# One transformer kernel, one core: the order of work inside its first attention stage

## Chip, cores and metric

The kernel runs on one core of a Trainium2 chip. The metric is the device time of one execution in microseconds (us); lower is better. TensorE (PE in the rows; its weight loads are PEld), VectorE (DVE), ScalarE (ACT), GpSimd (POOL) and SyncE (SP) each work through their own list of instructions and meet at semaphores.

## What is computed

Three transformer layers in fp32 over one sequence of 512 tokens and 1024 features. The mixer of the first one, cut to its attention:

```python
# four differential heads, two softmaxes each, causal, blocks of 128 queries
s = einsum('bhmqd,bhmkd->bhmqk', q, k) * scale
p = softmax(where(kpos <= qpos, s, NEG_INF))
a = p[:, :, 0] - lam * p[:, :, 1]
o_diff = rms_norm(a @ v, subln_g) * (1 - lambda_init)
# eight heads with three branches: compressed (31 keys), selected, window
o = gates[..., 0:1] * o_cmp + gates[..., 1:2] * o_sel + gates[..., 2:3] * o_win
return concatenate([o_diff, o], axis=-1) @ w_out
```

With 512 tokens all eight selected blocks and the whole window are in reach, so the selected and the window branch are causal attention over the tokens up to the query. The other layers have a gated short convolution, a stick-breaking attention and, in both, attention to a memory of 256 tokens. Each layer ends in a gated feed-forward part.

## The kernel before

Activations are kept transposed, features on the 128 partitions and tokens along the row. Weights stream through a ring of four units of 128x1024; ScalarE rounds a unit, GpSimd takes the rest, and TensorE multiplies three times for each block (L946 to L948). The program runs stage after stage: `gate_up`, `down`, the projections (`project`), attention, the output projection (`output`). All five engines have their own function for a stage, and the order of the calls there is the order in which that engine works.

The attention of the first mixer is the stage `attention("mix1")`. Its work is planned ahead in two tables, which every engine reads:

- A *quad* is a set of four members that share transposes and output. Quads 0 to 3 are the four differential heads (kind "diff"); the members of each are the four query tiles, with rows of 512, 384, 256 and 128 keys and two softmaxes each. After these come the four query tiles in the order 3, 0, 2, 1, each with six quads: selected, compressed, window for one half of the heads, and the same for the other. Their members are four heads. A row has (tile + 1) x 128 keys, or 31 for the compressed branch.
- An *event* is the step in which scores are made: one member of a differential quad (two score matrices), two members of another one (also two). So quads 0 to 3 are events 0 to 15, tile 3 is events 16 to 27, tile 0 events 28 to 39, tile 2 events 40 to 51 and tile 1 events 52 to 63.
- A *turn* is a key block of a quad that is transposed and multiplied with the values. `attention_events` says at which step it comes: the first half of a quad's blocks on one step, the second half on the next.

One event passes these engines:

1. TensorE: `scores` (L1220, L1197, with the mask by L1223, L1209 or L1206) into two of four PSUM banks. It waits for the exponentials two events back.
2. VectorE: `maximum` (L1666), the negated row maximum.
3. ScalarE: `exps` (L709), exponentials with their row sums into one of eight slots.
4. VectorE: `scale`, a reciprocal (L1674 or L1681) and the scaling (L1676 and L1677, or L1685), in place.

A turn goes on from there:

5. TensorE: `transposes` (L1238) into bank 4 or 5, when the four members are scaled.
6. ScalarE: `store` (L720) into one of the two buffers PT.
7. TensorE: `values` (L1255 or L1269) into the output bank 6 or 7.
8. VectorE: `take` (L1697) copies a finished output bank to SBUF.

`finish_heads(t)`, on ScalarE and VectorE, does the norm of the differential heads during quads 6 to 13 and splits finished tiles for the output projection into high and low part (L1440, L1739, L1749, L1751). `ssq` on TensorE (L1017) sums squares for it. `output("out1")` follows.

"mixA" and "mixB" are the memory attentions. They use the same tables, but run beside projections, event by event, in `mem_step` (TensorE, ScalarE) and in `mem_maxima` and `mem_scales` (VectorE).

Of the kernel before, what the change touches and what calls it, by code (L numbers as in the profile page):

```python
# [181 lines left out]
def attention_events(qs):  # L182

    events, turns = [], {}
    for t, x in enumerate(qs):
        ys = x["members"]
        groups = [[y] for y in ys] if x["kind"] == "diff" else [ys[0:2], ys[2:4]]
        for n, g in enumerate(groups):  # L190
            events.append(dict(t=t, members=g, first=n == 0, last=n == len(groups) - 1))
        half = (x["blocks"] + 1) // 2
        for b in range(x["blocks"]):
            turns.setdefault(len(events) + (b >= half) + (x["kind"] != "mem"), []).append((x, b))
    return events, turns


# [39 lines left out]
def program(nc, xT, memT, wstream, small, consts, constsb, out):  # L237
# [4 lines left out]
    with ctx:  # L242
# [268 lines left out]
        def _(act):  # L511
# [200 lines left out]
            def store(x, b):  # L712

                e = x["e"] + b
                act.wait_ge(tr_done, e + 1)
                if e >= 2:
                    act.wait_ge(pv_done, e - 1)
                kp = NCMP if x["kind"] == "cmp" else P
                c = b * P if x["kind"] == "diff" else 0
                act.activation(PT[0:kp, e % 2, c:S], PS[0:kp, 4 + e % 2, c:S],  # L720
                               ACT.Copy).then_inc(pt_ready, 1)
# [10 lines left out]
            def attention(part):  # L732
                events, turns = EVENTS[part]

                for k in range(len(events) + 3):
                    for x, b in turns.get(k, ()):
                        store(x, b)
                    if k < len(events):
                        for y in events[k]["members"]:
                            exps(y)  # L740
                        if part == "mix1" and events[k]["last"]:
                            finish_heads(events[k]["t"])
# [200 lines left out]
        def _(pe):  # L943
# [223 lines left out]
            def scores(part, ys):  # L1167
                y = ys[0]
                if part == "mix1" and y["s"] == 0:
                    pe.wait_ge(roped, 10)  # L1170
                if y["p"] == 4 * 4:
                    pe.wait_ge(roped, 14)
                    pe.wait_ge(cmp_taken, 2)
                if y["kind"] == "diff":
                    pair_scores(y)
                else:
                    two_scores(part, ys)
# [95 lines left out]
            def attention(part):  # L1273


                events, turns = EVENTS[part]
                for k in range(len(events) + 4):
                    if k < len(events):
                        scores(part, events[k]["members"])
                    for item in turns.get(k, ()):  # L1280
                        transposes(*item)
                    for item in turns.get(k - 1, ()):
                        values(part, *item)
                    if part == "mix1" and k < len(events) and events[k]["last"] and 1 <= events[k]["t"] - SUB_AT <= 4:
                        h = events[k]["t"] - SUB_AT - 1
                        pe.wait_ge(o_taken, 4)
                        if h:
                            pe.wait_ge(ln_done, NIDX["sub0"] + h)
                        ssq(f"sub{h}", 7)
# [123 lines left out]
        def _(dve):  # L1413
# [274 lines left out]
            def take(x):  # L1688
                dve.wait_ge(pv_done, x["e"] + x["blocks"])
                bank = PS[:, 6 + x["o"] % 2, :]  # L1690
                y = x["members"][0]
                if x["kind"] in ("diff", "mem"):
                    dst = W[:, y["chunk"], :]
                else:
                    dst = W[:, 4:8, y["tile"] * P:(y["tile"] + 1) * P]
                    bank = bank.rearrange("p (c s) -> p c s", c=4)
                dve.tensor_copy(dst, bank).then_inc(o_taken, 1)  # L1697
# [18 lines left out]
            def attention(part):  # L1716
                qs = ATT[part]
                events, turns = EVENTS[part]

                for k in range(len(events) + 1):  # L1720
                    if k < len(events):
                        for y in events[k]["members"]:
                            maximum(y)
                    if k:
                        for y in events[k - 1]["members"]:
                            scale(y)
                    if k < len(events) and events[k]["first"]:
                        t = events[k]["t"]
                        if t >= 3 and qs[t - 3]["end"]:
                            take(qs[t - 3])  # L1730
                        finish_heads(t)
                for x in qs[-3:]:
                    if x["end"]:
                        take(x)

# [244 lines left out]
```

## Time and profile before

| | |
|---|---|
| median of 3 runs | 2310.0 us (2309.7 to 2313.35) |
| the profiled execution | 2313.35 us |
| its span, first to last instruction | 2311.5 us |
| mean granted TensorE clock | 0.986 |
| busy: TensorE, VectorE, ScalarE, GpSimd | 2238.3, 961.0, 823.2, 976.2 us |
| the stage `attention("mix1")` | about 553.9 to 695.5 us of the span |

The profile is of one execution. "Idle before" is time in which an engine stood still ahead of an instruction, with the instruction that released it. A group's busy time is a sum over its instructions; matmuls are pipelined and their ends are modelled, so they overlap.

### The profile page before, as it was taken

Reading aid. Unit: us, or ns where it says so; the run is one execution under the profiler, and the core shown is the slowest. Engines: PE = TensorE matmul, PEld = TensorE weight load, DVE = VectorE, ACT = ScalarE, POOL = GpSimd, SP = SyncE. Lnnn points to the kernel's source line nnn. Section 1 sums busy time; section 2 is a strip of 40 time slices with the busy share of each in tenths; the row PEclk is TensorE's granted clock in tenths of the full one; section 3 lists DMA queues with packets and bytes.
Section 4 is the critical chain, followed back from the end, with each engine's and each line's share of the span. In section 5 each row is a group of like instructions: output and inputs, shape, how many; then the busy total and the mean of one; then the engine's idle time right before and its main releaser. Section 6 shows DMA issues by size and latency. Waiting matters only on the chain.

```text
span 2311.5 us, 28244 instructions
## 1 busy us (share of the span) xinstructions
PE 2238.3 (97%) x10366; PEld 1772.9 (77%) x10366; DVE 961.0 (42%) x1433; ACT 823.2 (36%) x1362; POOL 976.2 (42%) x435
## 2 busy tenths in 40 slices
PE   8999999999998999999999999999999889999997
PEld 6888887875446788888777888888877568888886
DVE  3211346356883411234675321134552653111345
ACT  4222335324873422223532422222342654222222
POOL 4444444553003544444453354444443434544442
PEclk9999999999999999999999999999999999999999
DMA  5222232332001222223232232232222002322221
GB/s 188 91 93 106 91 110 91 127 110 73 1 1 55 94 106 91 91 109 109 74 110 73 74 126 91 93 107 91 91 91 73 19 1 92 109 98 102 91 93 70
DMA packets 29800, 202.66 MB, mean 88 GB/s; under 512 B 3360, under 2 KB 4000, under 8 KB 6048
## 3 DMA queue, kind: packets, MB, share of 16 engines
q1 hardware_dynamic: 28800, 198.55, 24.3%
q10 hardware_dynamic: 928, 3.14, 0.4%
q8 instruction: 46, 0.75, 0.1%
q14 instruction: 26, 0.21, 0.0%
HBM read 198.54 MB, written 2.10 MB: 87 GB/s over the span
## 4 chain that ended last, share of the span: by engine, by line
PE 90%; DVE 6%; issue 1%; POOL 1%; ACT 1%; DVEq 0%; POOLq 0%; ACTq 0%
PE PS L946 27%; PE PS L948 27%; PE PS L947 27%; PE PS L1377 1%; PE PS L1238 1%; DVE NMAX L1666 1%; PE PS L1197 1%; PE PS L1269 1%; DVE ACC L1434 1%; PE PS L1361 1%; DVE TMP L1514 1%; PE PS L1389 1%; PE PS L1017 1%; POOL X L479 1%; DVE PB L1685 0%
## 5 line engine op out<-in xcount | busy, mean ns | idle before, releaser
L454 POOL TENSOR_TENSOR WL<-RAW,WH 128x1024 fp32r<-128x1024 f32 x368 | 910.1, 2477 | 1235.9 <-ACT WH L521 1235.9
L946 PE MATMUL PS<-XH,WH 128*128 128x512 f32 (+1 forms) x2200 | 866.1, 394 | 29.6 <-DVE XL L1426 20.2
L948 PE MATMUL PS<-XH,WL 128*128 128x512 f32 (+1 forms) x2200 | 853.4, 388 | 0.0
L947 PE MATMUL PS<-XL,WH 128*128 128x512 f32 (+1 forms) x2200 | 853.0, 388 | 0.0
L521 ACT ACTIVATE WH<-RAW 128x1024 fp32r<-128x1024 f32 x368 | 388.0, 1059 | 1261.2 <-PE PS L948 1217.4
L946 PEld LDWEIGHTS PS<-XH,WH 128*128 128x128 f32 x2200 | 415.6, 189 | 124.8 <-issue 27.2
L947 PEld LDWEIGHTS PS<-XL,WH 128*128 128x128 f32 x2200 | 415.7, 189 | 86.2 <-issue 4.1
L948 PEld LDWEIGHTS PS<-XH,WL 128*128 128x128 f32 x2200 | 415.4, 189 | 85.7
L946 PE MATMUL PS<-HH,WH 128*128 128x512 f32 x672 | 261.4, 389 | 0.0
L947 PE MATMUL PS<-HL,WH 128*128 128x512 f32 x672 | 261.4, 389 | 0.0
L948 PE MATMUL PS<-HH,WL 128*128 128x512 f32 x672 | 261.4, 389 | 0.0
L1457 DVE TENSOR_TENSOR Y<-RSTD,PS 128x512 f32<-128x512 f32 x88 | 60.4, 687 | 379.9 <-PE PS L948 379.9
L1481 DVE TENSOR_TENSOR HL<-WORK,HH 128x512 fp32r<-128x512 f32 x60 | 140.8, 2347 | 185.1 <-ACT HH L680 172.8
L1455 DVE TENSOR_TENSOR TMP<-RSTD,PS 128x512 f32<-128x512 f32 x88 | 60.5, 688 | 305.0 <-PE PS L948 294.0
L947 PEld LDWEIGHTS PS<-HL,WH 128*128 128x128 f32 x672 | 126.1, 188 | 26.3
L948 PEld LDWEIGHTS PS<-HH,WL 128*128 128x128 f32 x672 | 126.1, 188 | 26.2
L946 PEld LDWEIGHTS PS<-HH,WH 128*128 128x128 f32 x672 | 126.1, 188 | 26.0
L1426 DVE SCALAR_TENSOR_TENSOR XL<-X,SM,XH 128x512 fp32r<-128x512 f32 x64 | 66.0, 1049 | 67.4 <-ACT XH L534 67.4
L1460 DVE TENSOR_TENSOR WORK<-SQ,Y 128x512 f32 (+1 forms) x88 | 63.3, 720 | 19.8 <-ACT SQ L655 7.8
L1434 DVE TENSOR_TENSOR ACC<-ACC,SQ 128x512 f32<-128x512 f32 x66 | 57.2, 867 | 34.5 <-ACT SQ L543 30.3
L1666 DVE TENSOR_REDUCE NMAX<-PS 128x1 f32<-128x256 f32 (+4 forms) x160 | 58.9, 411 | 14.0 <-PE PS L1209 12.2
L534 ACT ACTIVATE XH<-X,SM 128x512 fp32r<-128x512 f32 x56 | 39.5, 719 | 56.2 <-POOL X L479 32.1
(195 smaller groups left out, 1581.4 us busy)
## 6 DMA issues: line engine op xcount, KB each, us to landing
RAW<-wstream SPq DMA_DIRECT2D x183, 1024.0 KB, 4.8
X<-xT SPq DMA_DIRECT2D x4, 512.0 KB, 9.4
WORK<-memT ACTq DMA_DIRECT2D x2, 1024.0 KB, 5.7
outT<-WORK SPq DMA_DIRECT2D x8, 256.0 KB, 2.1
RAW<-wstream SPq DMA_DIRECT2D x2, 512.0 KB, 6.5
PB<-WORK ACTq DMA_DIRECT2D x8, 127.8 KB, 2.3
CST<-consts SPq DMA_DIRECT2D x1, 912.0 KB, 11.1
WORK<-constsb SPq DMA_DIRECT2D x1, 256.0 KB, 12.9
```

The source lines that it names most:

```text
L454: pool.tensor_tensor(WL[:, s, :, :].rearrange("p a b -> p (a b)"), RAW[:, s, :], WH[:, s, :, :].rearrange("p a b -> p (a b)").bitcast(F), ...
L521: act.activation(WH[:, v % RING, :, :].rearrange("p a b -> p (a b)"), RAW[:, v % RING, :], ACT.Copy).then_inc(hi_done, 1)
L946: pe.matmul(o, wh, xh, start=start, stop=False)
L947: pe.matmul(o, wh, xl, start=False, stop=False)
L948: return pe.matmul(o, wl, xh, start=False, stop=stop)
L1426: dve.scalar_tensor_tensor(lo, src, gain(name, k), hi.bitcast(F), ALU.mult, ALU.subtract).then_inc(xn_ready, 1)
L1434: dve.tensor_tensor(ACC[:, :], SQ[:, 0, :] if k == 1 else ACC[:, :], SQ[:, k % 2, :], ALU.add).then_inc(sq_added, 1)
L1455: dve.tensor_tensor(TMP[:, s, :], RSTD[:, :], PS[:, 2 * s, :], ALU.mult).then_inc(g_scaled, 1)
L1457: dve.tensor_tensor(Y0[:, :], RSTD[:, :], PS[:, 2 * s + 1, :], ALU.mult).then_inc(gu_free, 1)
L1460: dve.tensor_tensor(h, SQ[:, s, :], Y0[:, :], ALU.mult).then_inc(h_ready, 1)
L1481: dve.tensor_tensor(HL[:, s, :], W[:, bass.ds(i * 2 + (s + 2), 1), :].rearrange("p a b -> p (a b)"), HH[:, s, :].bitcast(F), ALU.subtract) ...
L1666: dve.tensor_reduce(NMAX[:, s:s + 1], PS[:, score_bank(y, j), 0:y["n"]], AX.X, ALU.max, negate=True).then_inc(nmax_ready, 1)
```

## The change

Four places change, and only the order of calls:

- `attention_events`: turns of quads that are not "mem" come one step earlier.
- ScalarE's `attention`: it reads the turns of step k-1 at step k, so that its own order is what it was.
- TensorE's `attention`: `values` stand ahead of `transposes`, and the loop is one step shorter.
- VectorE's `attention`: `scale` of event k-1 stands ahead of `maximum` of event k. `finish_heads` comes at the first event of a quad, and `take` of the quad two back at the last event of a quad; before, it was the quad three back at the first event.

```diff
 def attention_events(qs):
@@
         for b in range(x["blocks"]):
-            turns.setdefault(len(events) + (b >= half) + (x["kind"] != "mem"), []).append((x, b))
+            turns.setdefault(len(events) + (b >= half), []).append((x, b))
@@ ScalarE
                 for k in range(len(events) + 3):
-                    for x, b in turns.get(k, ()):
+                    for x, b in turns.get(k - 1, ()):
                         store(x, b)
@@ TensorE
-                for k in range(len(events) + 4):
+                for k in range(len(events) + 3):
                     if k < len(events):
                         scores(part, events[k]["members"])
+                    for item in turns.get(k - 1, ()):
+                        values(part, *item)
                     for item in turns.get(k, ()):
                         transposes(*item)
-                    for item in turns.get(k - 1, ()):
-                        values(part, *item)
@@ VectorE
                 for k in range(len(events) + 1):
+                    if k:
+                        for y in events[k - 1]["members"]:
+                            scale(y)
                     if k < len(events):
                         for y in events[k]["members"]:
                             maximum(y)
-                    if k:
-                        for y in events[k - 1]["members"]:
-                            scale(y)
-                    if k < len(events) and events[k]["first"]:
                         t = events[k]["t"]
-                        if t >= 3 and qs[t - 3]["end"]:
-                            take(qs[t - 3])
-                        finish_heads(t)
-                for x in qs[-3:]:
+                        if events[k]["first"] and part == "mix1":
+                            finish_heads(t)
+                        if events[k]["last"] and t >= 2 and qs[t - 2]["end"]:
+                            take(qs[t - 2])
+                for x in qs[-2:]:
                     if x["end"]:
                         take(x)
```

## Rows read from the trace of the kernel before

**Rows 1.** The page, its first part: busy time, share, instructions.

```profile
PE 2238.3 (97%) x10366; PEld 1772.9 (77%) x10366; DVE 961.0 (42%) x1433; ACT 823.2 (36%) x1362; POOL 976.2 (42%) x435
```

**Rows 2.** Busy time by stretch: the stage, head pairs, one group, tiles 3, 0, 2, 1.

```profile
core 0: us, PE busy (x) PEld busy (x) DVE busy (x) ACT busy (x) POOL busy (x), PEclk, DMA share, GB/s
553.90:695.50 141.60, 129.49 (x836) 68.38 (x836) 119.68 (x393) 103.15 (x339) 0.00 (x0) 0.94 0.00 1
555.00:588.15 33.15, 28.91 (x146) 14.88 (x148) 30.47 (x78) 22.10 (x76) 0.00 (x0) 0.85 0.00 1
571.59:579.79 8.20, 7.43 (x45) 3.91 (x44) 7.66 (x20) 5.82 (x20) 0.00 (x0) 1.00 0.00 0
588.15:622.04 33.89, 32.06 (x206) 16.70 (x206) 27.81 (x81) 26.72 (x75) 0.00 (x0) 1.00 0.01 1
622.04:645.42 23.38, 21.46 (x149) 12.13 (x148) 19.51 (x82) 17.97 (x66) 0.00 (x0) 0.85 0.00 1
645.42:670.66 25.24, 23.79 (x173) 12.38 (x172) 21.26 (x74) 18.69 (x61) 0.00 (x0) 1.00 0.00 1
670.66:693.39 22.73, 21.46 (x161) 11.37 (x157) 19.59 (x79) 16.58 (x61) 0.00 (x0) 1.00 0.01 2
```

**Rows 3.** Who waited for whom in the stage: ScalarE's longest wait, times, longest.

```profile
ACT PT L720 <- PE PS L1238: 15.8, 22, 1.9
```

**Rows 4.** VectorE's timeline: start, duration, line, what, how many merged.

```profile
571.59 1.29 DVE L1666 TENSOR_REDUCE NMAX<-PS 128x1 f32<-128x512 f32 x2 [0.21 <-PE PS L1223]
572.79 0.15 DVE L1674 RECIPROCAL REC<-RSUM 128x2 f32<-128x2 f32 x1
...
573.64 1.02 DVE L1666 TENSOR_REDUCE NMAX<-PS 128x1 f32<-128x384 f32 x2
574.57 0.16 DVE L1674 RECIPROCAL REC<-RSUM 128x2 f32<-128x2 f32 x1
...
576.01 0.75 DVE L1666 TENSOR_REDUCE NMAX<-PS 128x1 f32<-128x256 f32 x2
...
586.72 0.48 DVE L1666 TENSOR_REDUCE NMAX<-PS 128x1 f32<-128x128 f32 x2
...
592.64 0.15 DVE L1681 RECIPROCAL REC<-RSUM 128x1 f32<-128x1 f32 x1
...
593.29 0.28 DVE L1666 TENSOR_REDUCE NMAX<-PS 128x1 f32<-128x31 f32 x2
...
599.22 0.15 DVE L1681 RECIPROCAL REC<-RSUM 128x1 f32<-128x1 f32 x1
...
599.62 0.68 DVE L1697 COPY WORK<-PS 128x512 f32<-128x512 f32 x1
```

**Rows 5.** ScalarE's timeline: first exponential and last read of two head-pair events.

```profile
572.32 0.69 ACT L709 ACTIVATE PB<-PS,NMAX 128x512 f32<-128x512 f32 x1 [1.41 <-DVE NMAX L1666]
...
573.56 0.20 ACT L709 ACTIVATION_READ_ACCUMULATOR TMP<-PS,NMAX 128x1 f32 x1
...
587.03 0.37 ACT L709 ACTIVATE ACC<-PS,NMAX 128x128 f32<-128x128 f32 x1 [0.43 <-DVE NMAX L1666]
...
587.64 0.20 ACT L709 ACTIVATION_READ_ACCUMULATOR TMP<-PS,NMAX 128x1 f32 x1
```

**Rows 6.** Timeline of the stage's end: last scale, transposes, stores, values, output projection.

```profile
692.98 0.41 DVE L1685 TENSOR_SCALAR ACC<-ACC,REC,GATE 128x256 f32<-128x256 f32 x1
...
693.45 0.33 PE L1238 MATMUL PS<-CST,ACC 128*128 128x128 f32 x1 [0.19 <-DVE ACC L1685]
...
693.81 1.08 ACT L720 ACTIVATE PT<-PS 128x512 f32<-128x512 f32 x2 [1.28 <-PE PS L1238]
...
694.46 1.14 PE L1269 MATMUL PS<-PT,WORK 128*64 128x256 f32 x8 [0.25 <-ACT PT L720]
...
695.53 0.50 PE L946 MATMUL PS<-XH,WH 128*128 128x512 f32 x1
```

**Rows 7.** TensorE's timeline: scores 512 wide at half and at full clock.

```profile
560.23 2.08 PE L1220 MATMUL PS<-WORK 64*128 64x512 f32 x4 [0.41 <-ACT TMP L709]
...
570.26 1.13 PE L1220 MATMUL PS<-WORK 64*128 64x512 f32 x4
```

## The prediction

> **What bounds the kernel now.** The page first: TensorE is busy 97% of the span and VectorE 42% [rows 1]. Those shares say nothing of the stage that the diff can move. `attention_events` serves three parts, but "mixA" and "mixB" go through `mem_step`, and for them the turns stay as they were; only `attention("mix1")` changes. Next the busy times by stretch: in that stage VectorE is busy 119.68 of 141.60 us and TensorE 129.49; among the head pairs (events 0 to 15) a group of four events takes 8.20 us, with 7.66 us of VectorE and 7.43 of TensorE [rows 2]. Then the waits: the longest are ScalarE's for TensorE's transposes, 15.8 us, and ScalarE is not the fullest engine [rows 3]. Last VectorE's timeline, for its order. Between a 512-wide event's maximum (571.59) and its scale (574.57) stands the next event's maximum (573.64) [rows 4]. So the exponentials of event k run on ScalarE while VectorE scales event k-1 and reduces event k+1. The head pairs are paced by a nearly full VectorE with TensorE close behind; the later tiles are paced mostly by TensorE, which waits only 1.83, 1.92, 1.45 and 1.27 us in them [rows 2].
>
> **The change, edit by edit.** No instruction is added or removed; orders move, on no DMA queue.
>
> *(a) VectorE: scale(k-1) now stands ahead of maximum(k).* scale(k-1) waits for the exponentials of event k-1, maximum(k) is queued behind it, exps(k) on ScalarE waits for maximum(k), and scale(k) for exps(k). Two overlapping lines become one ring with no branch. Its length for a 512-wide head pair: first maximum to first exponential 0.73 us (571.59 to 572.32); two exponentials with their reads 1.44 (572.32 to 573.76); a hand-over 0.06, an estimate by the last scale's end at 693.39 and TensorE's start at 693.45; scale up to the next maximum 1.44 (574.57 to 576.01). Sum 3.67. For 128 wide: 0.31 (586.72 to 587.03), 0.81 (587.03 to 587.84), 0.06, 0.85 (572.79 to 573.64), sum 2.03 [rows 4 to 6]. Widths 384 and 256 lie evenly between, so a group is four times the mean, 11.4 us. Four groups take 33.15 us now (555.00 to 588.15, first maximum of event 0 to that of event 16 [rows 2]); the ring makes them 45.6: **+12.4 us**. Nothing hides it: maximum(k) can't start before event k-1 is scaled, whatever TensorE does, and TensorE's 7.43 us fit inside 11.4. Bounds: 0.06 too high at every hand-over is 16 x 0.06 = 1.0 less; stores of ScalarE that delay an exponential by 0.1 at each event are 1.6 more.
>
> The same ring in the later events, which take two equal tiles: 512 wide 0.73 + 1.44 + 0.06 + 0.65 for the second scale (592.64 to 593.29) = 2.88. At 31 wide the scale is 0.40 (599.22 to 599.62), so 0.45 at 128, and the ring is 0.31 + 0.81 + 0.06 + 0.45 = 1.63; on the same line 1.3 for a compressed event [rows 4, 5]. A tile has eight wide and four compressed events: 28.2 us for tile 3, 18.2 for tile 0, and by the line between widths 24.9 for tile 2 (384) and 21.6 for tile 1 (256). Now they take 33.89, 23.38, 25.24 and 22.73 us, of which TensorE is busy 32.06, 21.46, 23.79 and 21.46 [rows 2].
> - Tile 3: the ring is well inside TensorE's work: 0, ends -1.8 and +2.
> - Tile 0: of VectorE's 19.51 us some 4.3 are head norms and takes (an estimate: the rest is 12 events' maxima and scales, 15.2); I take 3.0 of it, with ScalarE's share, as not covered. 18.2 + 3.0 = 21.2 to 23.4 now, part of it at half clock. I take -1.0, since the clock may fall again; ends -5.2 (the ring alone) and +2.
> - Tiles 2 and 1: ring and TensorE's work are about equal, and what alternates adds up: where the larger counts at each event, I estimate 27 and 22. I take +0.6 and -0.8; ends -1.5 and +2, -1.3 and +1.
> Together **-1.2 us**, ends -9.8 and +7.
>
> *(b) TensorE: transposes one event sooner, values ahead of them.* Transposes now wait for the scale of the event whose scores were issued one event before, instead of two. The next scores (1.13 us at 512 wide) and the values of two blocks (1.14) stand ahead of them [rows 6, 7]. Where the scale is later still, the ring is the limit and is priced already: 0 in the sum. ScalarE's stores stay where they are in its order (turn key and loop index shift together), so their transposes are a step older and the 15.8 us of waits mostly go. ScalarE is not the bound; they are worth 0 here, since ring (a) doesn't go through TensorE.
>
> At the end it costs. Now the transposes of both last blocks follow the last scale together, then both stores, then eight values: from 693.39 to 695.53, 2.14 us [rows 6]. After the change the second block's transposes stand behind the first block's values, which wait for its store. In turn: transpose 0.39 with its hand-over, store 0.60, values 0.65, transposes 0.60, store 0.60, values 0.57 = 3.4. **+1.3 us**; ends 0 and 2.
>
> *(c) `take` one event sooner, after a maximum; `finish_heads` ahead of it.* The copy takes 0.68 us (599.62 [rows 4]) and runs under exponentials of at least 0.81 (0.65 for compressed ones): 0. If that cover were gone, eight copies would be 5.4 us.
>
> **The clock.** The granted clock of the head pairs is 0.85 now: half rate (1.2 of 2.4 GHz) held for some 10 of the 33.15 us; tile 0 has 0.85 too, some 7 of 23.38 [rows 2]. With the ring TensorE has 7.43 us of work in 11.4, so each group has a stretch as thin as these. At half clock, scores of 512 took 2.08 us for 1.13 [rows 7]; by that ratio a group is 13.7 us of TensorE, 2.3 above the ring. Bounds 0 and 4 x 2.3 = 9.2. Both stretches of half rate ended again inside their phase, after some 10 and 7 us, and at half rate TensorE's work fills a group; so I take a third of the bound, nearer the case that the slack absorbs it: **+3.0 us**.
>
> The Trainium skill speaks for the upper bound: TensorE: Matmul & The Clock Gate, section HAM oscillation, has a kernel whose matrix engine waits in every tile and is throttled anew in each. By it the sum would be that of rival 1, about 2333 us.
>
> **Sum.** 12.4 - 1.2 + 1.3 + 3.0 = +15.5 us. The profiled execution had a time of 2313.35 us; with the sum it is 2328.9. It was the slowest of three, 3.35 above the median of 2310.0, which I take as its own; with the median the sum gives 2325.5: I say **2325 us**.
>
> **Rivals.**
> 1. *The clock stays low through the head pairs.* 9.2 instead of 3.0, and 2 more in tile 0: 2333. For it: thin work in each group. Against: both stretches now ended in 10 us or less.
> 2. *The later tiles give it back.* Sooner transposes remove TensorE's 6.5 us of waits in the four tiles, and its clock no longer falls in tile 0, 3.5 more: 12.4 - 10.0 + 1.3 = +3.7, 2314. Against: in tiles 0, 2 and 1 the ring is as long as TensorE's work.
> 3. *Faster: TensorE is the bound, and VectorE's order slack.* By busy shares TensorE stands first [rows 2]. If a group stayed at its 8.2 us, only 10.0 of gain less 1.3 are left: 2301. It decides where the ring of four events is under 8.2 us; the rows make it 11.4.
>
> On rival 3 the Trainium skill warns (Trace Analysis, section Identifying the Most-Contended Engine): matmul busy time is no measure of how near TensorE is to its limit, and weight loading should be read beside it. Weight loads are 68.38 of 141.60 us here [rows 2], so the trace agrees.
>
> **Chances.** Forecast 0.68, rival 1 0.20, rival 2 0.07, rival 3 0.05. Slower by over 0.2% (4.6 us, about what a measurement of this kernel tells from no change) 0.88, within it 0.07, faster 0.05. Range: from the forecast without a clock term and with half of what the tiles could give, 2310 + 12.4 - 4.9 + 1.3 = 2319, widened by 3 toward rival 2, to rival 1 with 3 more in the tiles: 2316 to 2336.
>
> **What would show it.** Event 0's to event 16's maximum takes 45 to 50 us. VectorE idles after each event's maxima until the exponentials end. ScalarE's waits for transposes fall from 15.8 us to under 5. The head pairs' clock is under 0.85. Tiles 3, 0, 2, 1 take 34, 22, 26, 22 us. From the last scale to the output projection are 3.4 us. It is wrong at (a) if four head-pair events stay under 10 us, at the tiles if they move by over 5 us together, and at the clock if half rate costs nothing or over 9.2 us.

## The result, and the profile after

The change makes the kernel slower: median 2344.6 us (2342.5 to 2350.9, 4 executions) beside 2311.5 us for the kernel before. Over all 13 recorded executions of the kernel after the median is 2348.1 us (2342.5 to 2352.8), and the ratio of 1.0158 (interval 1.0142 to 1.0175) is that of the 13. The forecast was 2325 us with a range of 2316 to 2336, 15.5 us slower; measured are 33.1 us by the first median and 36.5 by the second. The sign was right, the size was not. Three executions far outside the others (2698.8 us in run 7, 5710.0 in run 6, 4494.6 of the kernel before beside run 10) count in no ratio.

The profiled execution of the kernel after took 2344.8 us, its span is 2343.0 us. Its page, first part (line numbers of the kernel after are one lower):

```profile
PE 2250.0 (96%) x10366; PEld 1774.7 (76%) x10366; DVE 968.5 (41%) x1433; ACT 825.3 (35%) x1362; POOL 976.5 (42%) x435
```

The page says next to nothing [rows 1]: the same instructions, shares that differ by a point at most. The busy times by stretch say it: head pairs, one group of four events, tiles 3, 0, 2, 1.

```profile
553.38:600.64 47.26, 34.48 (x147) 17.21 (x147) 32.80 (x83) 22.19 (x76) 0.00 (x0) 0.75 0.00 1
564.71:576.04 11.33, 8.91 (x43) 4.62 (x42) 7.86 (x21) 5.82 (x20) 0.00 (x0) 0.87 0.01 2
600.64:643.02 42.38, 36.47 (x208) 18.66 (x208) 28.73 (x80) 27.92 (x76) 0.00 (x0) 0.92 0.00 1
643.02:671.95 28.93, 25.02 (x144) 13.88 (x145) 20.21 (x82) 17.81 (x65) 0.00 (x0) 0.73 0.00 1
671.95:700.87 28.92, 25.66 (x172) 12.90 (x170) 22.39 (x75) 19.00 (x61) 0.00 (x0) 0.97 0.00 1
700.87:728.66 27.79, 24.53 (x154) 12.59 (x154) 19.50 (x75) 17.20 (x60) 0.00 (x0) 0.88 0.01 1
```

Against [rows 2] the head pairs grew by 14.1 us and the four tiles by 8.5, 5.6, 3.7 and 5.1, together 22.8. Last scale to output projection takes 4.05 us (728.66 to 732.71) and was 2.14 [rows 6], 1.9 more. The stage is 38.8 us longer. It starts 1.6 us sooner, and the rest of the program behind it was 5.7 us shorter in this execution (1610.3 us for 1616.0): 38.8 - 1.6 - 5.7 = 31.5, the difference of the spans (2343.0 less 2311.5). That rest holds no edit, and in the fifteen other traces it takes 1612.1 to 1621.2 us, so the 5.7 is not put down to the change. Without it 37.2 us are left, near the 36.5 by which the median of the 13 executions is longer.

VectorE's timeline in that group, which answers to [rows 4]:

```profile
564.71 1.28 DVE L1665 TENSOR_REDUCE NMAX<-PS 128x1 f32<-128x512 f32 x2
566.91 0.17 DVE L1673 RECIPROCAL REC<-RSUM 128x2 f32<-128x2 f32 x1 [0.92 <-ACT TMP L708]
567.12 0.55 DVE L1675 TENSOR_SCALAR TMP<-TMP,REC,LAM 128x512 f32<-128x512 f32 x1
567.70 0.75 DVE L1676 SCALAR_TENSOR_TENSOR WORK<-WORK,REC,TMP 128x512 f32<-128x512 f32 x1
568.37 1.01 DVE L1665 TENSOR_REDUCE NMAX<-PS 128x1 f32<-128x384 f32 x2
```

Between the maximum of 512 and its reciprocal stands no other maximum any more, but an idle time of 0.92 us that ends with ScalarE's exponentials. From maximum to maximum it is 3.66 us (564.71 to 568.37); the prediction had 3.67.

The longest waits of the stage in the kernel after (waiter, released by: us in total, times, longest):

```profile
ACT PB L708 <- DVE NMAX L1665: 30.6, 27, 3.9
PEld PS L1268 <- ACT PT L719: 17.9, 29, 2.1
ACT PT L719 <- PE PS L1237: 15.0, 17, 2.0
...
DVE NMAX L1665 <- PE PS L1208: 12.5, 9, 2.6
PE PS L1268 <- ACT PT L719: 11.9, 16, 2.0
DVE REC L1673 <- ACT TMP L708: 11.4, 14, 0.9
...
DVE NMAX L1665 <- PE PS L1205: 8.4, 8, 2.6
```

ScalarE's wait for transposes is 15.0 us and was 15.8 [rows 3]; it was expected under 5. New is TensorE's wait for ScalarE's stores at the values, 11.9 us (0.6 in the kernel before). And VectorE, which should idle only for exponentials, waits for TensorE's masks, the last matmuls of the scores: 12.5 us in wide events, 8.4 in compressed ones. The first of these is no larger than before the change; what it should be compared with is the kernel with VectorE's new order alone (run 1 below). The two lines are of the kernel before and of run 1:

```profile
DVE NMAX L1666 <- PE PS L1209: 12.2, 13, 2.8
DVE NMAX L1666 <- PE PS L1209: 2.2, 2, 1.5
```

VectorE's order alone took nearly all of it away, and the sooner turns brought it back, with the 8.4 us on top (0.2 in the kernel before). This is what the prediction missed, and a stretch of tile 2, at a granted clock of 1.00, shows how it hangs together (start, duration, engine, line; several engines mixed):

```profile
677.66 1.08 ACT L719 ACTIVATE PT<-PS 128x512 f32<-128x512 f32 x2
...
678.35 0.28 DVE L1665 TENSOR_REDUCE NMAX<-PS 128x1 f32<-128x31 f32 x2
...
678.79 0.20 PEld L1268 LDWEIGHTS PS<-PT,WORK 128*64 128x64 f32 x4 [0.29 <-ACT PT L719]
...
679.38 0.65 PE L1237 MATMUL PS<-CST,PB 128*128 128x128 f32 x4
...
679.73 0.30 DVE L1684 TENSOR_SCALAR ACC<-ACC,REC,GATE 128x31 f32<-128x31 f32 x1
...
679.97 0.92 PE L1196 MATMUL PS<-WORK 64*128 64x384 f32 x4
...
680.81 0.28 PE L1208 MATMUL PS<-CSB 128*128 128x128 bf16 x2
...
681.08 1.02 DVE L1665 TENSOR_REDUCE NMAX<-PS 128x1 f32<-128x384 f32 x2 [1.05 <-PE PS L1208]
```

VectorE ends its scale at 680.03 and could reduce the next event. The scores aren't there: they stand behind transposes (679.38), these behind values (second half from 678.79), and these behind ScalarE's store. From maximum to maximum it is 2.73 us (678.35 to 681.08), where the ring of VectorE and ScalarE had been put at 1.3 for a compressed event.

The end of the stage, which answers to [rows 6]:

```profile
728.25 0.41 DVE L1684 TENSOR_SCALAR ACC<-ACC,REC,GATE 128x256 f32<-128x256 f32 x1
...
729.08 0.60 ACT L719 ACTIVATE PT<-PS 128x512 f32<-128x512 f32 x1 [1.13 <-PE PS L1237]
729.73 0.65 PE L1268 MATMUL PS<-PT,WORK 128*64 128x256 f32 x4 [0.69 <-ACT PT L719]
...
731.00 0.60 ACT L719 ACTIVATE PT<-PS 128x512 f32<-128x512 f32 x1 [1.33 <-PE PS L1237]
...
731.65 1.12 PE L1268 MATMUL PS<-PT,WORK 128*64 128x256 f32 x4 [0.69 <-ACT PT L719]
732.71 0.80 PE L945 MATMUL PS<-XH,WH 128*128 128x512 f32 x1
```

Transpose, store, values, transposes, store, values, one behind the other as forecast; the last four values took 1.12 instead of 0.65, as the clock had fallen to half.

### The profile page after: what moved, and what is told of

Its sections match the earlier page's. It is cut to its first block, busy times and chain, and to the rows that moved or that the text cites. A ratio compares the mean times of both kernels' runs of the same rounds, so it can differ in the third digit from the quotient of the medians.

```text
span 2343.0 us, 28244 instructions
## 1 busy us (share of the span) xinstructions
PE 2250.0 (96%) x10366; PEld 1774.7 (76%) x10366; DVE 968.5 (41%) x1433; ACT 825.3 (35%) x1362; POOL 976.5 (42%) x435
## 4 chain that ended last, share of the span: by engine, by line
PE 88%; DVE 6%; ACT 2%; issue 2%; POOL 1%; DMA 0%; DVEq 0%; SPq 0%; ACTq 0%; POOLq 0%
PE PS L945 27%; PE PS L947 26%; PE PS L946 26%; PE PS L1268 1%; PE PS L1237 1%; PE PS L1376 1%; DVE ACC L1433 1%; PE PS L1196 1%; DVE TMP L1513 1%; PE PS L1360 1%; DVE NMAX L1665 1%; POOL X L478 1%; PE PS L1388 1%; PE PS L1016 1%; PE PS L1092 0%
## 5 line engine op out<-in xcount | busy, mean ns | idle before, releaser
L947 PEld LDWEIGHTS PS<-HH,WL 128*128 128x128 f32 x672 | 126.1, 188 | 26.4
L1433 DVE TENSOR_TENSOR ACC<-ACC,SQ 128x512 f32<-128x512 f32 x66 | 57.2, 866 | 34.5 <-ACT SQ L542 30.3
L1665 DVE TENSOR_REDUCE NMAX<-PS 128x1 f32<-128x256 f32 (+4 forms) x160 | 59.0, 411 | 22.9 <-PE PS L1208 12.5
L533 ACT ACTIVATE XH<-X,SM 128x512 fp32r<-128x512 f32 x56 | 39.5, 720 | 55.2 <-POOL X L478 32.1
## 6 DMA issues: line engine op xcount, KB each, us to landing
WORK<-constsb SPq DMA_DIRECT2D x1, 256.0 KB, 11.8
```

What stands on the lines that cost most here:

```text
L947: return pe.matmul(o, wl, xh, start=False, stop=stop)
L1433: dve.tensor_tensor(ACC[:, :], SQ[:, 0, :] if k == 1 else ACC[:, :], SQ[:, k % 2, :], ALU.add).then_inc(sq_added, 1)
L1665: dve.tensor_reduce(NMAX[:, s:s + 1], PS[:, score_bank(y, j), 0:y["n"]], AX.X, ALU.max, negate=True).then_inc(nmax_ready, 1)
```

## The experiments

All runs in one table: median, ratio to the kernel before on the same chip with its interval, and from the profiled execution the time between the first maxima of events 0, 16, 28, 40, 52 and 63 (head pairs, tiles 3, 0, 2, 1), each within 0.1 us. The medians are of 4 to 10 executions.

| kernel | median us | ratio (interval) | pairs | 3 | 0 | 2 | 1 |
|---|---|---|---|---|---|---|---|
| before | 2311 to 2314 | | 33.2 | 33.9 | 23.4 | 25.2 | 19.9 |
| after (2348.1 over 13 executions) | 2344.6 | 1.0158 (1.0142, 1.0175) | 47.3 | 42.4 | 28.9 | 28.9 | 25.6 |
| 1 VectorE's order alone | 2333.5 | 1.0089 (1.0072, 1.0106) | 45.3 | 37.3 | 26.4 | 26.8 | 22.6 |
| 2 the same, head pairs only | 2324.0 | 1.0048 (1.0030, 1.0066) | 45.3 | 33.0 | 23.0 | 26.8 | 19.9 |
| 3 the same, tiles only | 2319.6 | 1.0033 (1.0021, 1.0044) | 32.3 | 38.1 | 25.2 | 28.2 | 20.8 |
| 4 TensorE's order alone | 2376.0 | 1.0271 (1.0254, 1.0288) | 41.9 | 49.0 | 32.9 | 37.2 | 33.3 |
| 5 after, values behind | 2344.8 | 1.0137 (1.0120, 1.0153) | 46.6 | 43.2 | 30.8 | 28.9 | 21.8 |
| 6 before, values ahead | 2317.3 | 1.0019 (1.0009, 1.0029) | 33.4 | 33.4 | 23.7 | 27.0 | 20.5 |
| 7 after, norms behind stores | 2342.0 | 1.0129 (1.0108, 1.0149) | 46.2 | 36.9 | 28.1 | 29.1 | 24.3 |
| 8 before, norms behind stores | 2315.9 | 1.0016 (1.0006, 1.0026) | 33.1 | 35.5 | 28.2 | 25.2 | 19.9 |
| 9 after with filler | 2348.0 | 1.0156 (1.0138, 1.0175) | 45.3 | 43.5 | 26.9 | 30.3 | 25.4 |
| 10 before with filler | 2317.0 | 1.0018 (1.0008, 1.0028) | 33.9 | 35.8 | 22.5 | 27.0 | 21.5 |
| 11 after, short stores | 2338.8 | 1.0109 (1.0092, 1.0125) | 45.2 | 38.2 | 25.0 | 31.3 | 21.6 |
| 12 VectorE's order, short stores | 2329.3 | 1.0077 (1.0059, 1.0095) | 45.2 | 34.6 | 24.9 | 26.4 | 20.8 |
| 13 after, old takes | 2351.4 | 1.0163 (1.0141, 1.0186) | 45.8 | 41.2 | 26.4 | 32.0 | 24.4 |
| 14 VectorE's order, new takes | 2332.9 | 1.0088 (1.0069, 1.0107) | 45.2 | 37.3 | 26.0 | 28.1 | 20.8 |
| 15 after, exponentials ahead | 2459.5 | 1.0634 (1.0616, 1.0652) | 63.4 | 71.5 | 41.7 | 56.1 | 48.8 |

An interval is 2 to 5 us wide to either side, so smaller steps between two kernels are not told apart by the times alone. Where a run is compared with the kernel after, the median of the 13 executions goes with the ratios. A single tile of a trace scatters too: tile 2 took 26.8 us in run 2, which changes nothing there, and 25.2 in the kernel before.

**Runs 1 to 3: VectorE's order.** On the kernel before, `scale(k-1)` is put ahead of `maximum(k)`; in runs 2 and 3 only for k up to 16 and only above 16.

```diff
+                    if k:
+                        for y in events[k - 1]["members"]:
+                            scale(y)
                     if k < len(events):
                         for y in events[k]["members"]:
                             maximum(y)
-                    if k:
-                        for y in events[k - 1]["members"]:
-                            scale(y)
```

> VectorE's scale(k-1) ahead of maximum(k) alone; turns, TensorE's order, take and finish_heads as before. Theory ring (VectorE and ScalarE in lock step, in the head pairs): event 0's to event 16's maximum 45 to 48 us, tiles within 4 us of before together, so 2311 + 14 = about 2325. Theory second ring (the loss in the tiles comes from TensorE's values waiting for ScalarE's stores): the same 2325, and TensorE waits under 3 us for stores. Theory that VectorE's order alone makes the whole loss: 2340 or more, tiles up by 15 or more.

> The kernel before with VectorE's scale ahead of maximum up to event 16 only. Ring theory: event 0 to 16 takes 45 to 46 us as in the run with the whole swap, tiles as before within 2: +12, 2324. If the swap's cost in the tiles in that run only followed from a late or cold start, the tiles stay up by 5 or more here too: 2330.

> The kernel before with VectorE's scale ahead of maximum from event 17 on only. Theory of lock step (at each event the longer of ring and TensorE's work counts, since nothing runs ahead): tiles up by 8 to 10 as in the run with the whole swap, head pairs unchanged: 2321. The recorded step for the tiles (+-1): 2312.

The head pairs take 45.3 us in both kernels with the new order there: the ring, four times 11.33. That is +12.1 us in the trace and +11.0 in the median (2324.0 less 2313.0). In the tiles the new order costs 6.6 us in the median of run 3 (2319.6 less 2313.0) and 9.9 in its trace (112.3 for 102.4). Both came out near the medians that the ring and lock step (no engine runs ahead of the others) gave, 2324 and 2321. Together they are 17.6 us, for 21.0 in the median of run 1, which lies between the 2325 and the 2340 expected for it. What is missing from run 1 to the kernel after, 11 us of median or 15 by the 13 executions, must be in the other edits.

The steps from maximum to maximum in the tiles, added up by the kind of event, show where each edit costs. Before, the wide events take 69.9 us and the compressed ones 32.6. In run 1 it is 80.7 and 32.4: VectorE's order costs in the wide events alone. In the kernel after it is 82.2 and 43.7: the sooner turns cost in the compressed ones.

**Runs 4 to 6: TensorE's order.** Run 4 is the kernel before with the turns one step sooner, ScalarE's index and TensorE's loop as changed, VectorE untouched. Run 5 is the kernel after with `transposes` ahead of `values` again; run 6 the kernel before with only these two exchanged.

```diff
-            turns.setdefault(len(events) + (b >= half) + (x["kind"] != "mem"), []).append((x, b))
+            turns.setdefault(len(events) + (b >= half), []).append((x, b))
...
-                    for item in turns.get(k, ()):
-                        transposes(*item)
                     for item in turns.get(k - 1, ()):
                         values(part, *item)
+                    for item in turns.get(k, ()):
+                        transposes(*item)
```

> Turns one step sooner and values ahead of transposes on TensorE alone; VectorE's order as before. Theory ring: 0 to 2 us over before (the stage's end), 2312. Theory second ring: head pairs within 2 us of before, the tiles up by 5 to 12 us, most of it in the half of tile 3 and in tile 0 where ScalarE has the head norms between its exponentials and its stores, so 2317 to 2324; TensorE's waits for stores over 6 us. If sooner transposes help, under 2309.

> The changed kernel with TensorE's values behind its transposes again; all else as changed. Theory second ring: transposes no longer stand behind a wait for a store, so 5 to 15 us of the tiles' 22 come back: 2330 to 2339; head pairs still 45 us or more. Rival, that the place of values does not matter: 2344, within 3.

> The kernel before with TensorE's values ahead of its transposes, turns and VectorE's order as before. The theory (the place of the values costs nothing as long as transposes have two steps of slack): within 2 us of before, 2311 to 2315. The rival (values ahead of transposes are themselves a cost, as they make the transposes wait for a store): over 5 us slower, 2318 or more.

Run 4 is the surprise: one step less of slack costs 63.5 us (2376.0 less 2312.5), nearly twice the whole change, where 2312 or 2317 to 2324 was expected. Its trace, among the head pairs:

```profile
562.25 1.29 DVE L1666 TENSOR_REDUCE NMAX<-PS 128x1 f32<-128x512 f32 x2 [0.44 <-PE PS L1223]
...
564.03 0.35 DVE L1677 SCALAR_TENSOR_TENSOR PB<-PB,REC,TMP 128x128 f32<-128x128 f32 x1
...
564.44 1.11 PE L1238 MATMUL PS<-CST,PB 128*128 128x128 f32 x4 [1.48 <-DVE PB L1677]
...
565.49 1.65 PE L1220 MATMUL PS<-WORK 64*128 64x384 f32 x4
...
567.26 3.30 PE L1255 MATMUL PS<-PT,WORK 128*128 128x512 f32 x4
567.40 1.02 DVE L1666 TENSOR_REDUCE NMAX<-PS 128x1 f32<-128x384 f32 x2 [3.01 <-PE PS L1223]
...
570.36 0.58 PE L1238 MATMUL PS<-CST,PB 128*128 128x128 f32 x3
...
570.87 0.70 PE L1220 MATMUL PS<-WORK 64*128 64x256 f32 x4
...
571.77 0.76 DVE L1666 TENSOR_REDUCE NMAX<-PS 128x1 f32<-128x256 f32 x2 [1.91 <-PE PS L1223]
```

VectorE scales event 3 (564.03) behind the maximum of event 4 (562.25), the transposes need that scale (564.44, after 1.48 us of waiting), the next scores stand behind the transposes (565.49), and the next maximum behind the scores (567.40): 5.15 us from maximum to maximum. A ring over TensorE, which with the old turns had a whole event of slack. In the step after it, 4.37 us, the transposes (570.36) read members that had long been scaled; there they and the next scores stand behind TensorE's own values, 3.30 us long at half the clock. VectorE waits 41.4 us for masks in this kernel, the longest wait of its stage:

```profile
DVE NMAX L1666 <- PE PS L1209: 41.4, 25, 3.7
```

Not all of the 63.5 us is this ring at full clock: the granted clock was 0.80 in the head pairs and 0.76 in the tiles, for 0.85 and 0.97 before, and where TensorE is in the ring a slower TensorE makes it longer. The two were not separated.

So with sooner turns VectorE's new order is needed, and it repairs a part: 2344.6 for 2376.0. The order of values and transposes matters little with sooner turns. Run 5 is level by the first four executions (2344.8 for 2344.6) and 3.3 us less than the median of the 13; its stage is 2.9 us shorter in the trace, 1.2 of it at the end, and the wait of 11.9 us for stores moves to the transposes, 10.0 us. The 5 to 15 us expected did not come back. On the kernel before it costs 4.8 us in the median of run 6 and as much in the stage of its trace, half of it behind the last maxima; that lies between the two bounds expected.

**Runs 7 and 8: head norms.** ScalarE's `finish_heads` of a quad, up to four activations of 0.61 to 0.67 us, goes behind the next step's stores.

```diff
                     for x, b in turns.get(k - 1, ()):
                         store(x, b)
+                    if 1 <= k <= len(events) and events[k - 1]["last"]:
+                        finish_heads(events[k - 1]["t"])
                     if k < len(events):
                         for y in events[k]["members"]:
                             exps(y)
-                        if part == "mix1" and events[k]["last"]:
-                            finish_heads(events[k]["t"])
```

> The changed kernel with ScalarE's finish_heads moved from behind the exponentials to behind the next step's stores. Theory second ring with the head norms as its longest link: the second half of tile 3 (events 22 to 27), 25.7 us, falls to about 19, and tile 0 by 2 or more: 2334 to 2338. Rival, that the head norms are not in the ring and it is half clock that stretches these events: 2344, within 3.

> The kernel before with only ScalarE's head norms moved behind the next step's stores. In the changed kernel this took 5.5 us off events 22 to 27. Here events 22 to 27 take 18.5 us against 15.4 for 16 to 21 without norms. If the norms delay stores here too: 2 us faster, 2310. If before's spare event hides them: within 1 us.

The kernel after, ScalarE's timeline where tile 3 lost most (event 23's exponentials end at 622.33, the stores come at 624.90):

```profile
623.13 0.63 ACT L542 ACTIVATE SQ<-WORK 128x512 f32<-128x512 f32 x1 [0.80 <-PE PS L1016]
623.66 0.67 ACT L550 ACTIVATE LNV<-PS,EPSB 128x512 f32<-128x512 f32 x1
624.37 0.63 ACT L553 ACTIVATE RSTD<-LNV 128x512 f32<-128x512 f32 x1
624.90 1.07 ACT L719 ACTIVATE PT<-PS 128x512 f32<-128x512 f32 x2
```

With the norms behind the stores tile 3 takes 36.9 us for 42.4 in the trace, so they lie in the path there. The median is 2.6 us under that of the first four executions and 6.1 under that of the 13; the intervals overlap a little (1.0108 to 1.0149 and 1.0142 to 1.0175). By its number alone the run would fit the rival, 2344 within 3; it is the trace that speaks for the norms. On the kernel before neither expectation came true: the same edit makes it 2.9 us slower (2315.9; ratio 1.0016), and in the trace tile 0 takes 28.2 us for 23.4.

**Runs 9 and 10: the clock.** Twelve small products ahead of each quad's first transposes, 336 in all, whose results are overwritten.

```diff
+                if b == 0 and x["kind"] != "mem":
+                    for _ in range(12):
+                        pe.matmul(PS[:, 4 + e % 2, 0:P], IDB, CSB[:, B_CAUSAL:B_CAUSAL + P], start=True, stop=True)
```

> The changed kernel with twelve more small matmuls ahead of each quad's first transposes, written into the bank that these overwrite; some 0.7 us of TensorE work at full clock in a place where it often waits. If half clock is a large part of the loss in the tiles: granted clock up from 0.85 in the stage, tiles shorter, 2335 to 2342. If half clock costs little because the ring is the limit: 2344 to 2350, though the clock is higher.

> The kernel before with the same filler as in the kernel after with filler: twelve 128-wide bf16 products ahead of each quad's first transposes, 336 in all, for which the records there show 0.075 us each from one to the next (25.1 us). The theory that TensorE's own work paces the four tiles before the change, and that chains over three engines pace them after it: what after swallowed almost whole (3.4 us more in the median) is paid here. 24 of the 28 fillers lie in the tiles, 24 x 12 x 0.075 = 21.5 us, less up to 3.5 that a full clock gives back in tile 0 and a part that fits into TensorE's present waits of 6.5 us in the tiles: 2322 to 2332, the head pairs unchanged near 33. The rival, that half clock is what the stage pays for and TensorE has room in both kernels: the filler brings the clock to 1.00 in head pairs and tile 0 and the kernel isn't slower, 2306 to 2313.

Busy times and granted clock of the kernel after with filler, its tiles:

```profile
599.80:725.80 126.00, 113.36 (x947) 67.56 (x947) 88.97 (x302) 81.47 (x257) 0.00 (x0) 0.97 0.00 1
```

The same stretch without filler, the kernel after:

```profile
600.64:726.47 125.83, 110.39 (x671) 57.55 (x671) 89.02 (x303) 80.92 (x257) 0.00 (x0) 0.88 0.00 1
```

The clock goes from 0.88 to 0.97 and the tiles take 126.00 us for 125.83; the median, 2348.0, is that of the 13 executions. So half clock is not what the tiles lost, unless the filler cost just what the clock gave. In the kernel before the stretch is 102.41 us, and 106.80 with filler (run 10):

```profile
588.15:690.56 102.41, 96.36 (x666) 51.60 (x667) 85.49 (x304) 78.35 (x256) 0.00 (x0) 0.97 0.01 1
588.80:695.60 106.80, 104.88 (x943) 65.00 (x944) 85.77 (x303) 77.65 (x256) 0.00 (x0) 1.00 0.01 1
```

There the filler is paid, but with 4.4 us (2.7 in the median), not the 21.5 less 3.5 and 6.5 that were expected; that step of the theory, that TensorE's records fill the tiles before, fell. So did the prediction's premise that TensorE paces the tiles. The rival missed too: the clock rose in tile 0, from 0.85 to 1.00, but stayed at 0.85 in the head pairs, and the kernel did not stay level. The added products made TensorE's busy time in the tiles longer by 104.88 - 96.36 = 8.5 us only.

**Runs 11 and 12: shorter stores.** In the tiles `store` copies 128 of 512 columns; the rest of each store is left out, so the values multiply old numbers there. Run 11 on the kernel after, run 12 on that of run 1.

```diff
-                act.activation(PT[0:kp, e % 2, c:S], PS[0:kp, 4 + e % 2, c:S],
+                end = S if x["kind"] in ("diff", "mem") else P
+                act.activation(PT[0:kp, e % 2, c:end], PS[0:kp, 4 + e % 2, c:end],
```

> The kernel after with ScalarE's store of a turn in the four tiles cut to 128 of its 512 columns (the rest is left out, so the values multiply old numbers); everything else as after. The theory that a second ring through TensorE (exponentials, stores behind them on ScalarE, values, transposes, next scores, next maximum) adds to the tiles because the turns come one step sooner: the stores lie in it, so the tiles fall by more than 5 us together, 2335 or less. The rival that only VectorE's order with ScalarE's exponentials (the ring of scale, maximum, exponentials) paces the tiles: stores lie beside it, within 2 us of after, about 2344.

> The kernel with VectorE's order alone, its turns one step later as before, and the same shortened stores in the four tiles (part of each store is left out). The theory of the second ring: with the turns a step later stores have slack, so at most 3 us less than VectorE's order alone measured, 2331 to 2334. The rival that stores delay the exponentials on ScalarE whatever the turns: as many us less here as in the kernel after with shortened stores.

The medians fall by 5.8 us (9.3 from the median of the 13) and by 4.2, the tiles' traces by 9.8 (116.0 for 125.8) and 6.4 (106.7 for 113.1). The stores count in both and seem to count more with sooner turns, but neither result fits its expectation fully, and by the medians and their intervals the two theories are hardly told apart.

**Runs 13 and 14: takes.** The kernel after with VectorE's `take` at its old place, and run 1 with it at the new one.

```diff
+                    if k < len(events) and events[k]["first"]:
                         t = events[k]["t"]
-                        if events[k]["first"] and part == "mix1":
-                            finish_heads(t)
-                        if events[k]["last"] and t >= 2 and qs[t - 2]["end"]:
-                            take(qs[t - 2])
-                for x in qs[-2:]:
+                        if t >= 3 and qs[t - 3]["end"]:
+                            take(qs[t - 3])
+                        finish_heads(t)
+                for x in qs[-3:]:
```

> The kernel after with the takes (and VectorE's head norms behind them) back at their place of before: at the first event of a quad, for the quad three back. The theory that the loss between VectorE's order alone and the kernel after lies in the next scores standing behind sooner transposes: the takes are no part of it, within 2 us of after, 2342 to 2346. The rival that a take one event sooner waits for its values and holds up VectorE's maxima: 4 us or more less than after, 2340 or less.

> VectorE's order alone, with the takes moved one event sooner as in the kernel after, while the turns stay a step later. The theory that a take is harmless as long as its values are done: here they are a step later, so VectorE waits for some of the values and passes the wait on to its maxima; 0 to 6 us more than VectorE's order alone, 2333 to 2340. The rival, that the takes are the loss between the two kernels: 8 us or more, 2341 or more.

Neither is measurably faster for it: 2351.4 for 2344.6 (2348.1 over the 13), and 2332.9 for 2333.5. The takes are not the loss. What is left between run 14 and run 5 is one thing: both have VectorE's and ScalarE's work in the same order, and on TensorE `scores(k+1)` stands behind the transposes and values of a step in run 5 and ahead of them in run 14. That costs 11.8 us (2344.8 less 2332.9; ratios 1.0137 and 1.0088, intervals apart). In the tiles of the traces it is 124.8 us for 112.1, and 9.1 of these 12.7 us lie in the compressed events (42.1 for 33.0).

**Run 15: exponentials ahead of stores.** On the kernel after ScalarE does the exponentials of step k first, then the stores, then the head norms.

```diff
-                    for x, b in turns.get(k - 1, ()):
-                        store(x, b)
                     if k < len(events):
                         for y in events[k]["members"]:
                             exps(y)
-                        if part == "mix1" and events[k]["last"]:
-                            finish_heads(events[k]["t"])
+                    for x, b in turns.get(k - 1, ()):
+                        store(x, b)
+                    if part == "mix1" and k < len(events) and events[k]["last"]:
+                        finish_heads(events[k]["t"])
```

> The kernel after with ScalarE's exponentials of event k ahead of its stores of the same step. The theory of a second ring (stores, values, transposes, next scores, next maximum): stores are later by the exponentials (0.7 to 1.4 us) wherever they were ready, and values and the scores behind them too; 3 us or more slower than after, 2348 or more. The rival that the exponentials wait behind stores whose transposes aren't done (ScalarE waits 15.0 us for them in after's stage), and that this lengthens the ring of VectorE and ScalarE: 3 us or more faster, 2341 or less.

It costs 115 us over 2344.6 (111 over 2348.1). The rival would have had it faster. The trace, among the head pairs:

```profile
571.11 0.98 ACT L719 ACTIVATE PT<-PS 128x512 f32<-128x512 f32 x2
...
571.76 3.35 PE L1254 MATMUL PS<-PT,WORK 128*128 128x512 f32 x4 [3.60 <-ACT PT L719]
...
574.90 0.85 PE L1237 MATMUL PS<-CST,PB 128*128 128x128 f32 x3
575.68 1.23 PE L1219 MATMUL PS<-WORK 64*128 64x256 f32 x4
...
577.16 0.76 DVE L1665 TENSOR_REDUCE NMAX<-PS 128x1 f32<-128x256 f32 x2 [4.58 <-PE PS L1222]
```

TensorE waits 3.60 us for the store, then values, transposes and scores follow in its own order, and VectorE has waited 4.58 us for the scores' mask. This is the second ring: maximum, exponentials, store, values, transposes, next scores, next maximum. In the kernel after it is there with the stores ahead of the exponentials, at 2.73 us in the stretch of tile 2 shown above. The run shows that stores lie in the ring and which way it goes; its size holds half clock too, as the granted clock was 0.65 in head pairs and tiles, for 0.75 and 0.88 in the kernel after, and the values above ran at half of it.

No kernel of the fifteen beats the kernel before.

## Why the prediction was right or wrong

1. *(a), the ring in the head pairs: right.* +12.4 us was said for the ring; runs 1 and 2 show 45.3 us, +12.1, and a group 11.33 for 11.4. Rival 3, which read the slack from busy shares, is out.
2. *(a), the tiles: wrong in size.* -1.2 us was taken, ends -9.8 and +7. With VectorE's order alone they cost 6.6 us in the median (run 3), 9.9 in the trace: at the upper end or past it. The step that failed is the comparison tile by tile. It set the ring's sum against TensorE's sum and let the larger one count, and so took 0 for tile 3. But there the eight wide steps took 22.4 us before, less than the ring's 23.0, and the four compressed ones 11.5, more than its 5.2. In lock step nothing runs ahead, so the larger counts at each event: in run 1 the wide ones take 26.0 and the compressed ones stay at 11.3, and tile 3 costs 3.4 us (4.2 in run 3). Taking the larger of ring and present step at each event gives 6.5 us for the four tiles, an estimate from the trace of the kernel before, about two thirds of what the traces show. That the compressed events are held up by TensorE's work is shown only in part: VectorE waited 2.2 us for masks in run 1, and ScalarE's stores, which stand ahead of the exponentials, waited 8.8 us for transposes. I had estimated 27 us for tile 2 event by event and then took less; it measured 28.1 in run 3 and 26.8 in run 1. That step explains only 1.2 us of the miss.
3. *(b), the sooner turns: wrong.* Priced 0, because "ring (a) doesn't go through TensorE". True of that ring. But the edit closes another: with the next scores behind values that wait for a store, and behind transposes that wait for a scale one event old, TensorE is part of a ring too. It costs 11.8 us with VectorE's new order (run 14 to run 5) and 63.5 alone, half clock included (run 4). This is the largest miss. ScalarE's waits for transposes didn't fall under 5 us: they were 15.8 before, 8.8 in run 1 with the old turns, and 15.0 after. Here transposes that stood a step sooner in TensorE's list did not come sooner in time, as their inputs set them.
4. *Head norms.* 3.0 us was allowed for them in tile 0; the trace shows them in tile 3, where run 7 takes 5.5 us off.
5. *The end of the stage.* +1.3 us was said; from the last scale, where the term was taken, it is +1.9, with the last values at half clock. From the maxima of event 63 it is 6.24 for 4.97 us, +1.3, but that agreement is luck: VectorE's order brings the last scale 0.6 us nearer to them, which the prediction did not count.
6. *The clock.* +3.0 us was said, from 0 to 9.2. The head pairs' granted clock fell as expected, to 0.75, and they took 47.26 us where the ring is 45.3: 1.9. It lies in two steps that begin at half clock, 4.46 and 3.67 us where the ring is 3.10, in which VectorE waited 1.28 and 0.49 us for TensorE's masks. In run 1 the clock was 0.77 there and cost nothing, and in run 11, whose head pairs are those of the kernel after, it was 0.85 and they took 45.2 us. So the ring's slack swallowed half rate except in those two steps. In the Trainium skill (TensorE: Matmul & The Clock Gate, section HAM oscillation) an engine that waits in every tile is throttled anew in each. The trace agrees in part: the clock fell three times in the head pairs, for one time before, though not in every group. The price of 9.2 us didn't come, since only two steps waited for TensorE.

The sum by the trace: 12.1 + 1.9 in the head pairs, 22.8 in the tiles, 1.9 at the end. With the measured tiles in the place of its term the prediction's sum is 12.4 + 22.8 + 1.3 + 3.0 = 39.5, 2349.5 with the median, for 2344.6 measured in the first four executions and 2348.1 in all 13. Rival 2, by which the tiles give 10 us back, had the wrong sign. Of the 22.8 some 10 belong to VectorE's order (run 3); that the rest comes from the next scores standing behind the sooner turns is shown by runs 14 and 5, and that stores lie in that ring by runs 11 and 15. Left open is how much of it each turn takes, and how much half clock adds in the tiles: the filler's cost and gain may have cancelled in run 9. A filler that uses no time on TensorE wasn't tried.

## What to carry to other kernels

When an edit takes one step of slack out of a software pipeline, write down every cycle that it closes, over all engines and with each engine's own order as an edge, and price the longest; a ring that avoids an engine doesn't say that no other ring passes it. In lock step add the larger of the candidates event by event, not the larger of two sums. A step that is shorter than the new ring today costs, even where the sum over its tile is longer.

## What the runs showed of the hardware

TensorE's records nearly filled the tiles of the kernel before, 96.36 of 102.41 us, and still some 280 further products of 128 columns fitted in for 4.4 us, with 8.5 us more of busy time, while weight loads went from 51.60 to 65.00. The Trainium skill (Perfetto Trace Analysis, section Identifying the Most-Contended Engine) says that matmul busy time is not a good measure of how close TensorE is to its limit. This trace agrees. In the kernel after a higher granted clock came without any gain: 0.97 for 0.88, the same 126 us, with the filler's own work in it.
